# Output projection after the merge: the second chunk's low-weight products moved ahead of most low-tile products, and the modulation sums cut in four groups

**Trace summary.** The page is one execution under the profiler, slowest core; times in us unless marked ns, Lnnn a source line. Parts: engine busy times, 40 slices in busy tenths (PEclk is TensorE's granted clock), DMA queues, the critical chain, the costliest instruction groups (busy, mean ns, idle before and its releaser), DMA issues.

```text
span 3432.2 us, 44159 instructions
## 1 busy us (share of the span) xinstructions
PE 3379.9 (98%) x15792; PEld 2785.6 (81%) x15792; DVE 2015.7 (59%) x3202; ACT 1436.9 (42%) x2515; POOL 1579.8 (46%) x829
## 2 busy tenths in 40 slices
PE   9999999999999999999999999999999999999998
PEld 8877887888888778878888887888888887888887
DVE  5775666112367656751223675769865676759953
ACT  3256743332333567442323456333333447333332
POOL 3447454444434574544443642445543641435543
PEclk9999999999999999999999999999999999999999
DMA  4311123222332111322343221532344221532322
GB/s 173 110 57 44 38 88 115 98 98 98 109 108 99 50 44 46 112 102 98 115 142 118 69 87 60 180 123 105 134 140 138 69 87 56 184 120 100 134 98 99
DMA packets 96890, 346.65 MB, mean 101 GB/s; under 512 B 12640, under 2 KB 13408, under 8 KB 96096
## 3 DMA queue, kind: packets, MB, share of 16 engines
q1 hardware_dynamic: 96736, 344.62, 28.9%
HBM read 338.15 MB, written 6.29 MB: 100 GB/s over the span
## 4 chain that ended last, share of the span: by engine, by line
PE 85%; DVE 8%; ACT 5%; issue 2%; ACTq 0%; DVEq 0%
PE ps L392 43%; PE ps L817 15%; PE ps L1426 4%; PE ps L550 4%; ACT arena L1299 3%; PE ps L403 3%; DVE split L1270 2%; PE ps L1709 2%; PE ps L1206 1%; PE ps L789 1%; PE ps L1919 1%; DVE ps L1262 1%; PE ps L805 1%; PE ps L1229 1%; PE ps L461 1%
## 5 line engine op out<-in xcount | busy, mean ns | idle before, releaser
L315 POOL TENSOR_TENSOR weights_lo<-arena,weights_hi 128x1024 fp32r<-128x1024 f32 x462 | 1169.4, 2532 | 1450.0 <-ACT weights_hi L285 1349.0
L285 ACT ACTIVATE weights_hi<-arena 128x1024 fp32r<-128x1024 f32 x490 | 516.8, 1055 | 609.0 <-PE ps L817 354.9
L392 PE MATMUL ps<-moving_hi,weights_hi 128*128 128x512 f32 x2144 | 536.3, 392 | 3.3 <-ACTq L278 1.8
L392 PE MATMUL ps<-moving_lo,weights_hi 128*128 128x512 f32 x2144 | 531.2, 390 | 0.0
L392 PE MATMUL ps<-moving_hi,weights_lo 128*128 128x512 f32 x2144 | 530.0, 389 | 0.0
L392 PEld LDWEIGHTS ps<-moving_hi,weights_hi 128*128 128x128 f32 x2144 | 399.8, 188 | 89.8 <-ACT weights_hi L285 4.0
L392 PEld LDWEIGHTS ps<-moving_hi,weights_lo 128*128 128x128 f32 x2144 | 402.2, 188 | 82.9
L392 PEld LDWEIGHTS ps<-moving_lo,weights_hi 128*128 128x128 f32 x2144 | 401.1, 188 | 83.8 <-issue 1.0
L336 DVE TENSOR_TENSOR moving_lo<-arena,moving_hi 128x512 fp32r<-128x512 f32 x196 | 204.5, 1094 | 224.0 <-ACT moving_hi L331 223.9
L534 POOL TENSOR_TENSOR weights_lo<-arena,weights_hi 128x512 fp32r<-128x512 f32 x80 | 104.9, 1321 | 274.2 <-ACT weights_hi L285 193.4
L1299 ACT ACTIVATE arena<-ps,arena 128x512 f32<-128x512 f32 (+1 forms) x320 | 165.9, 525 | 121.7 <-DVE arena L1262 121.5
(11 more groups left out here) (396 smaller groups left out, 5436.6 us busy)
## 6 DMA issues: line engine op xcount, KB each, us to landing
arena<-wstream SPq DMA_DIRECT2D x532, 512.0 KB, 3.3
arena<-modw SPq DMA_DIRECT2D x64, 512.0 KB, 3.9
arena<-modw_first SPq DMA_DIRECT2D x32, 512.0 KB, 4.1
layer_input<-arena SPq DMA_DIRECT2D x2, 2048.0 KB, 10.2
arena<-layer_input SPq DMA_DIRECT2D x2, 2048.0 KB, 8.1
arena<-xT SPq DMA_DIRECT2D x4, 512.0 KB, 5.6
outT<-arena SPq DMA_DIRECT2D x8, 256.0 KB, 2.1
arena<-con SPq DMA_DIRECT2D x1, 1285.0 KB, 10.5
```

Source lines behind the costliest of these rows:

```text
L285: m.nc.scalar.activation(m.w_hi[:, (base + j) % 2, :], slab(m, base + at), ACT.Copy).then_inc(hi_ready, 1)
L315: m.nc.gpsimd.tensor_tensor(m.w_lo[:, n, :], slab(m, base + (j if at is None else at)), m.w_hi[:, n, :].bitcast(F32), ALU.subtract)\
L392: mm = m.nc.tensor.matmul(bank, unit_tile(w, k), a[:, k, :], start=(p == 0 and k == 0), stop=(p == 2 and k == KD - 1))
```

**Timings so far.**

- median of 3 runs: 3432.03 us
- the profiled execution's own span: 3432.2 us
- TensorE matmul busy: 3379.9 us, 98% of the span
- weight loads (overlap it): 2785.6 us, 81%
- VectorE / GpSimd / ScalarE busy: 2015.7 / 1579.8 / 1436.9 us
- chain that ended last: TensorE 85%, VectorE 8%, ScalarE 5%

**Task.**

```python
# first stack
x = x + (g_a * o_a + g_b * o_b + g_c * o_c) @ w_out
# second stack
mod = c @ mod_w[l] + mod_b[l]
sh1, sc1, g1, sh2, sc2, g2 = [m[:, None, :] for m in jnp.split(mod, 6, axis=-1)]
h = _rmsnorm(x, norm1_g[l]) * (1.0 + sc1) + sh1
x = x + g1 * _mixer(h, ...)            # _mixer ends in (g_a * y_a + g_b * y_b) @ w_out
h = _rmsnorm(x, norm2_g[l]) * (1.0 + sc2) + sh2
```

**Patch.** In `linear_stage` alone, `first_products` takes a new order behind the high products of chunk 1. Before, the eight low-tile products of chunk 0 came next, then those of chunk 1, then the low-weight products of chunk 1, and in the second stack all modulation sums stood ahead of these three. Now three low-tile products of chunk 0 are followed by the low-weight products of chunk 1, and the other low-tile products of both chunks are mixed. The 16 sums are cut in groups of four: one between chunk 0's low-tile products, one at the end of both chunks, and two behind the first and second pass of chunk 2. VectorE's bias additions are cut in two: the part with `g1` ahead of the first evacuation, the other behind the third. All four projections take the new order; only the two of the second stack have sums.

```diff
+    if joined:
+        def low(c, numbers):
+            for n in numbers:
+                if c == 0:
+                    pe.wait_ge(src_lo, n + 1)
+                mm = product(c, m.w_hi, a_lo, order[n], stop=(n == KD - 1))
+            if n == KD - 1:
+                mm.then_inc(chunk_done, 1)
+
+        low(0, range(0, 3))
+        pe.wait_ge(lo_ready, 2)
+        for k in order:
+            product(1, m.w_lo, a_hi, k)
+        low(0, range(3, 5))
+        if sums:
+            sums(pe, 0)
+        low(0, range(5, 7))
+        low(1, range(0, 3))
+        low(0, range(7, KD))
+        low(1, range(3, KD))
+        if sums:
+            sums(pe, 1)
+        return
@@ linear_stage, TensorE @@
+            first_products(pe, m, (m.ps[:, 0, :], m.ps[:, 1, :]), hi_ready, lo_ready, src_hi, src_lo, chunk_done, after,
+                           joined=True, sums=after.pe_tail)
             for g in range(2, last if leave else body):
                 if after.freed:
                     take(pe, after.freed(g))
-                split_products(pe, m, base, 0, g, body, m.ps[:, g, :], hi_ready, lo_ready).then_inc(chunk_done, 1)
+                for p in range(3):
+                    mm = split_pass(pe, m, base, 0, g, body, m.ps[:, g, :], hi_ready, lo_ready, p)
+                    if g == 2 and p < 2 and after.pe_tail:
+                        after.pe_tail(pe, 2 + p)
+                mm.then_inc(chunk_done, 1)
@@ linear_stage, VectorE @@
             if after.dve_end:
-                after.dve_end(dve)
+                after.dve_end(dve, 0)
             take(dve, after.all_ready)
             for g in range(last):
                 evacuate(dve, g)
+                if g == 2 and after.pe_tail:
+                    after.dve_end(dve, 1)
                 if g > 1:
                     add_square(dve, g - 1)
@@ merge_stage @@
+        def dve_end(dve, n):
+            dve.wait_ge(mod_summed, n + 1)
+            add_modulation_bias(m, (2, 4)[n], 1, m.ps[:, 7, KD * n:KD * (n + 1)]).then_inc(mod_biased, 1)
+            dve.wait_ge(mod_biased, n + 1)
+            if n:
+                modulated_gain(m, 1, 4, "g2")
+
+        def pe_tail(pe, quarter):
+            if quarter == 0:
+                pe.wait_ge(gated, 8 * NB)
+                pe.wait_ge(mod_added, KD)
+            for n in range(KD // 2 * quarter, KD // 2 * (quarter + 1)):
+                mm = nc.tensor.matmul(m.ps[:, 7, n:n + 1], unit_tile(m.mod_accs[:, 2 * (n // KD), :], n % KD), m.ones[:, 0:1], start=True, stop=True)
+            if quarter % 2:
+                mm.then_inc(mod_summed, 1)
```

More of the change, by code:

```diff
@@ L393, in split_pass, with first_products @@
     return mm
-def first_products(pe, m, banks, hi_ready, lo_ready, src_hi, src_lo, chunk_done, after=After(), middle=None, lag=0, later=None):
+def first_products(pe, m, banks, hi_ready, lo_ready, src_hi, src_lo, chunk_done, after=After(), joined=False, sums=None, lag=0, later=None):
     a_hi, a_lo = m.a_hi, m.a_lo
@@ L437, in first_products @@
         product(1, m.w_hi, a_hi, k, start=(n == 0))
-    if middle:
-        middle(pe)
+    if joined:
[20 more added lines that the diff above has]
+        return
     for n, k in enumerate(order):
@@ L636, in _ @@
             pe.sem_inc(chunk_done, 1)
-            first_products(pe, m, (m.ps[:, 0, :], m.ps[:, 1, :]), hi_ready, lo_ready, src_hi, src_lo, chunk_done, after, after.pe_tail)
+            first_products(pe, m, (m.ps[:, 0, :], m.ps[:, 1, :]), hi_ready, lo_ready, src_hi, src_lo, chunk_done, after,
+                           joined=True, sums=after.pe_tail)
             for g in range(2, last if leave else body):
```

**Outcome.** The kernel needs nearly the same time, 0.27% more.

The change made the kernel slower. The median is 3442.42 us against 3434.02 us for the kernel before, nine runs of each; the ratio is 1.0027, with a 95% interval of 1.0017 to 1.0036, that is 6 to 12 us. The time lies just above the predicted range (3429 to 3441 us); the kernel before itself came out 2.0 us above the 3432.03 us from which the forecast went.

What follows compares the result with a forecast made beforehand. The prediction took TensorE to bound the kernel, partly through a slow clock. From 3432.03 us it added 2 us with a clock that holds and 2 us for renewed clock falls, giving 3436 us, between 3429 and 3441.

Steps and rivals of the forecast that it cites:

- the direction: Whole kernel: slower, 3436 us; chances 0.06 for faster by over 0.2%, 0.76 for within 0.2%, 0.18 for slower.
- the chain: Ahead of chunk 2: evacuation 0, square 0, then rounding, 2.4 us, no longer covered by 16 products; pause of nearly 3 us.
- the fall of the clock: Second-stack layers, at a 3 us pause beside four sums: some fall again, 0 to 1.7 us per layer, another 2 us.
- The slow clock behind the sums costs 5.1 us, and cutting the sums can win it: Second stack, low-tile products behind the sums: slow clock loses 3.4 and 1.7 us, which cutting the sums could win.
- about 0.15 us worse per layer: First stack: 1.4 us low-tile wait filled, chunk 0 ends 1.1 us later, chain holds chunk 2; 0.15 us worse, twice.
- Chunk 2 starts 1.8 us sooner in the last layer: Last layer: chunk 2 starts near 3008.2 instead of 3009.99, but about 1.8 us of sums inside it leave no gain.
- evacuation 0 at its old time: Last layer: evacuation 0 put at about 3005.7, as before, though it also waits for a group's bias.
- 2 us forecast with a clock that holds: Four stages: last layer gains nothing, other second-stack layer 1.6 us later, first stack 0.15 us worse twice; 2 us slower.
- 2 + 2: Whole kernel: 2 us slower if the clock holds, another 2 us for some fall of the clock; sum 3436 us.

**Why the prediction missed.**

The main cause of the slowdown is a pause of TensorE ahead of chunk 2 (the third 128 columns of the output projection), and a fall of the clock behind it. The high weights of chunk 2 come at the end of a chain: evacuation 0 (VectorE takes chunk 0 out of PSUM), the square of that output tile, then the rounding of the weights on ScalarE, 2.4 us together. The change puts the end of chunk 0 close to the end of chunk 1, and lets evacuation 0 wait for a group of sums behind both. TensorE then paused 2.81 us in each second-stack layer and 1.48 us in each first-stack layer. With the weights rounded ahead of the square, and all else of the change kept, the pauses went to 0.2 us or less, the clock stayed at 1.00, and the kernel went from 1.0027 to 0.9994 of the one before. In the four stages, each counted from the start of chunk 1's high products to the start of chunk 3, this took out 13.3 us, 8.2 us of pauses and 5.0 us of clock; the whole time shows some 11 us of it. The same early rounding without the change gave 0.9998, so it has no gain of its own.

The forecast had the direction and the chain right. Two terms of its sum failed: the fall of the clock, put at 2 us, cost 5.0 us, and a wait for a low tile (the rest that rounding leaves of an activation tile, made by VectorE), 2.0 us in all, was not in it. Point by point:

- *The slow clock behind the sums costs 5.1 us, and cutting the sums can win it.* Right as to the clock, not as to what can be won. With the cut alone, and the old product order, the clock stayed at 1.00 and the second-stack stages took 17.8 us instead of 18.1 and 19.7: 2.2 us of the 5.1. With fewer sums ahead of them, the low-tile products met low tiles that were not made yet, and TensorE's weight loads waited 1.6 us per layer.
- *The chain to chunk 2's high weights is laid bare, for nearly 3 us in the second stack.* Right: 2.81 us. Both ends of the pause came about 1 us later than forecast, which is the low-tile wait of the last point. The first stack was forecast about 0.15 us worse per layer and came out 0.3 us worse, behind a pause of 1.48 us.
- *Some fall of the clock again, 0 to 1.7 us per layer, 2 us in all.* This term failed by its size. The clock fell to half behind both pauses, 1.6 us lost in a stretch of 3.45 us in the third layer and 3.4 us in a stretch of 7.8 us in the last, 5.0 in all. The change won nothing of the 5.1 us; it moved them. The falls hang on the pause: with early rounding they were gone, although the sums stayed where the change puts them. With the second group of sums moved up instead, the pause shrank to 1.54 us, the clock stayed at 1.00, and the stages came back by 7.1 of the 9.0 us that they had lost (the whole time only by some 5 us: 1.0012 of the kernel before, interval 1.0003 to 1.0022). Of these 7.1 us about 2.5 are the two shorter pauses, the rest the clock.
- *Chunk 2 starts 1.8 us sooner in the last layer.* Measured from chunk 1's high products it started 0.9 us sooner. The missing term is a wait of 1.0 us for the third low tile, in both second-stack layers; the forecast kept evacuation 0 at its old time and had no such wait there. The eight low tiles take 7.1 us, which looks like an even pace of 0.9 us each. They are seven at about 0.7 us and one of 2.9 us, and that one falls into GpSimd's subtraction for the low weights of chunk 1. Before, the stretch of sums covered it.

The subtractions of low tiles in that layer (minimum, median and maximum in ns), and GpSimd's instruction beside them:

```profile
L336 DVE TENSOR_TENSOR moving_lo<-arena,moving_hi x8: 678/680/2934, 3000.6 to 3007.1; 128x512 fp32r<-128x512 f32 x8
```

```profile
3001.29 2.95 POOL L315 TENSOR_TENSOR weights_lo<-arena,weights_hi 128x1024 fp32r<-128x1024 f32 x1 [5.56 <-ACT weights_hi L285]
```

The long subtraction is the third: it began at 3001.85 us, while GpSimd's instruction ran, and ended 0.5 us behind that one's end. The Trainium skill, "SBUF — State Buffer", section "SBUF: two separate sides", says that VectorE and GpSimd hold a shared port pair as an exclusive lock for a whole instruction, and that a VectorE instruction with two SBUF inputs takes part in it when the GpSimd instruction reads SBUF. The trace agrees: the one subtraction took 2.93 us instead of 0.68.

The sum, put right: 2 us forecast with a clock that holds, plus twice 1.0 us for the low tile, plus 5.0 us of clock, is about 9 us, and the four stages grew by 9.0 us; the measured time grew by 8.4 us. The forecast had 2 + 2.

The two parts of the change did not add up. The product order alone made the stages 4.2 us longer (1.0010, interval 1.0001 to 1.0020), the cutting of the sums alone made them 2.2 us shorter (whole time level, 1.0006, interval 0.9996 to 1.0015), and both together made them 9.0 us longer. The difference comes for the most part from the place of the second group, which only together stands behind the last product and ahead of evacuation 0: with that group moved up, both together cost 1.9 us.

Two things stay open. Stage times and whole times differ by 2 to 4 us in three of the runs: the whole time showed less gain than the stages with early rounding and with the cut alone, and more loss with the second group moved up. The intervals are 3 us wide to either side, and falls of the clock elsewhere can hide a good part of that: the norm behind the last projection alone took 9.9 to 12.2 us over the seven profiled executions. And what made the clock fall was not separated: whether the pause of 2.81 us alone, or the 0.8 us of one-column sums ahead of it as well, since in the kernel with the pause of 1.54 us the sums had moved too. The length of a pause does not decide it by itself: elsewhere in all seven traces, at about 230 and 1158 us, TensorE paused 1.62 us, ran two products, paused 0.65 us, and then ran at half clock.

**What to carry to other kernels.**

When products are mixed to fill a wait, look at what the end of the first chunk releases: here its last product started a chain of 2.4 us to the next weights, and the 16 products behind it had been its cover. An order that fills 1.4 us of waits for low tiles and leaves five products as cover won nothing in the first stack (0.3 us lost per layer); with the weights rounded early, the same order won 1.0 us there. Small work, such as sums of one column, belongs where its result is not needed yet, and not at the end of the stretch that a consumer waits for.

**What the runs showed of the hardware.**

- TensorE's clock fell with thin work as well as behind a pause. Before, 32 one-column instructions in 3.6 and 4.4 us were followed by half clock (1.2 of 2.4 GHz) while the engine never stopped, and in the last layer the clock fell already among them. After, groups of eight in 0.95 us were not followed by a fall, nor were 16 in 1.8 us between full products in two of the other kernels; the pause of 2.81 us with a group of eight ahead of it was. Pauses of 1.48 and 1.54 us ahead of chunk 2 were not followed by a fall in any of the kernels, but in another part of the program a pause of 1.62 us with one of 0.65 us close behind it was, in all seven traces. The Trainium skill, "TensorE: Matmul & The Clock Gate", Part 1, says that the default state is throttled and that activity releases it. The trace agrees in that the four falls in this stage, two before and two after, each ended while TensorE was at work without a pause, for the most part on products of 512 columns.
- The same pause of 2.81 us was followed by a loss of 1.6 us in one layer and of 3.4 us in the other; the cost of one more pause differed by nearly 2 us between two equal layers.
- A VectorE subtraction of two SBUF inputs, 0.68 us by itself, took 2.93 us where it met a GpSimd subtraction of 2.95 us, and TensorE waited 1.0 us for its result.
